# First mixer of a two-block model: division by the bound inside the head norm, norm scales per token, two tiles for the gated rows

**Profiler page.** One profiled execution on the slowest core, in us unless ns is written; L12 is line 12 of the kernel. 1 busy time (PEld: TensorE's weight loads), 2 busy tenths in 40 slices (PEclk: granted clock), 3 DMA queues, 4 the chain that ended last, 5 costly groups with the idle time before them and its releaser, 6 DMA issues.

```text
span 2341.0 us, 25524 instructions
## 1 busy us (share of the span) xinstructions
PE 2085.6 (89%) x10048; PEld 1523.4 (65%) x10048; DVE 945.5 (40%) x1144; ACT 669.5 (29%) x843; POOL 367.4 (16%) x354
## 2 busy tenths in 40 slices
PE   6997755787777778999989999999999999999997
PEld 5884542332223226888867888887788977888876
DVE  5428641000000004677765332334775434432333
ACT  3433220000000003566654221223222333221222
POOL 0000002000000000555541110111343101100100
PEclk9998777999999999999999999999999999999999
DMA  5220144999999995211112222223222322232220
GB/s 201 85 96 1 67 197 192 422 422 421 421 421 421 421 421 203 73 55 64 64 61 90 90 90 92 98 98 108 90 73 91 144 72 90 90 108 90 90 90 37
DMA packets 57639, 378.08 MB, mean 162 GB/s; under 512 B 8944, under 2 KB 9040, under 8 KB 13904
## 3 DMA queue, kind: packets, MB, share of 16 engines
q1 hardware_dynamic: 51120, 363.02, 39.6%
q0 software_dynamic: 6432, 13.83, 1.7%
HBM read 370.99 MB, written 15.26 MB: 165 GB/s over the span
## 4 chain that ended last, share of the span: by engine, by line
PE 63%; DMA 19%; DVE 9%; issue 5%; ACT 3%; POOL 1%; SPq 0%; DVEq 0%; POOLq 0%; ACTq 0%
PE bank L543 18%; PE bank L544 18%; PE bank L545 18%; DMA moe_w<-weights_in 17%; PE bank L762 3%; DVE o_tmp L2084 1%; DVE w_lo L1640 1%; POOL k_rot L2474 1%; PE bank L836 1%; PE bank L739 1%; DVE k_dec L2060 1%; PE bank L660 1%; DMA x_rows<-token_rows,slots 1%; PE bank L1129 1%; DVE tile L1757 1%
## 5 line engine op out<-in xcount | busy, mean ns | idle before, releaser
L543 PE MATMUL bank<-u_hi,w_hi 128*128 128x512 f32 x1216 | 488.6, 402 | 0.7 <-issue 0.7
L544 PE MATMUL bank<-u_lo,w_hi 128*128 128x512 f32 x1216 | 480.8, 395 | 0.0
L545 PE MATMUL bank<-u_hi,w_lo 128*128 128x512 f32 x1216 | 480.4, 395 | 0.0
L1640 DVE TENSOR_TENSOR w_lo<-raw,w_hi 128x2048 fp32r<-128x2048 f32 x96 | 231.7, 2413 | 285.7 <-ACT w_hi L1188 285.4
L739 PE MATMUL bank<-moe_w,xe 128*64 128x512 f32 x1088 | 259.3, 624 | 91.0 <-DMA moe_w<-weights_in 89.9
L543 PEld LDWEIGHTS bank<-u_hi,w_hi 128*128 128x128 f32 x1216 | 228.5, 188 | 57.2 <-issue 3.5
L544 PEld LDWEIGHTS bank<-u_lo,w_hi 128*128 128x128 f32 x1216 | 228.4, 188 | 55.6 <-issue 2.4
L545 PEld LDWEIGHTS bank<-u_hi,w_lo 128*128 128x128 f32 x1216 | 228.2, 188 | 55.8
L1188 ACT ACTIVATE w_hi<-raw 128x2048 fp32r<-128x2048 f32 x96 | 183.6, 1913 | 273.6 <-PE bank L545 272.7
L739 PEld LDWEIGHTS bank<-moe_w,xe 128*64 128x64 f32 x1088 | 90.5, 143 | 259.0 <-issue 258.8
L543 PE MATMUL bank<-w_hi,u_hi 128*128 128x256 f32 (+1 forms) x512 | 154.6, 302 | 12.5 <-DVE u_lo L1775 6.8
(11 more groups left out here) (406 smaller groups left out, 2752.5 us busy)
## 6 DMA issues: line engine op xcount, KB each, us to landing
moe_w<-weights_in SPq DMA_DIRECT2D x204, 1024.0 KB, 25.2
raw<-weights_in SPq DMA_DIRECT2D x128, 1024.0 KB, 4.8
y_pairs<-pair_rows SPq DMA_DIRECT2D x4, 1024.0 KB, 7.9
res<-x_in SPq DMA_DIRECT2D x1, 2048.0 KB, 7.9
token_rows<-xn POOLq DMA_DIRECT2D x1, 2048.0 KB, 8.7
v_rows<-vals SPq DMA_DIRECT2D x2, 1024.0 KB, 4.3
vals<-v_rows SPq DMA_DIRECT2D x2, 1024.0 KB, 6.9
out<-out_tile SPq DMA_DIRECT2D x4, 512.0 KB, 2.6
```

The source lines that it names most:

```text
L543: nc.tensor.matmul(out_ap, a_hi, b_hi, start=first, stop=False)
L544: nc.tensor.matmul(out_ap, a_hi, b_lo, start=False, stop=False)
L545: return nc.tensor.matmul(out_ap, a_lo, b_hi, start=False, stop=last)
L1640: nc.vector.tensor_tensor(w_lo[:, n % 2], raw[:, n % RAW], w_hi[:, n % 2].bitcast(F32), ALU.subtract) \
```

**Timings so far.**

| what | value |
|---|---|
| time, median of 3 runs | 2344.38 us (2342.97 to 2344.76) |
| time of the profiled execution | 2342.92 us |
| its span | 2341.0 us |
| busy over the span: PE, DVE, ACT, POOL | 89%, 40%, 29%, 16% |
| one turn of the mixer, 219.40 to 239.90 us: PE, DVE, ACT busy | 15.92, 19.95, 8.59 us |
| granted TensorE clock in that turn | 0.75 of full |
| last head, 239.90 to 264.00 us: PE, DVE, ACT busy | 11.48, 23.38, 6.59 us |
| granted TensorE clock there | 0.64 of full |

**Task.**

```python
def head_rms(x):
    return x * lax.rsqrt(jnp.mean(x * x, axis=-1, keepdims=True) + EPS)      # EPS = 1e-6

# mLSTM, 4 heads of 128 features
h = numer / jnp.maximum(jnp.abs(nq), jnp.exp(-m_t))[..., None]
h_m = jax.nn.sigmoid(o_pre) * h
y_m = head_rms(h_m) * g_mlstm_out
# gMLP, 8 groups of 64 features
mix = jnp.einsum('gts,bnsgc->bntgc', w_spatial * tri, vb) + b_spatial.T[:, :, None]
gated = u * mix
y_g = head_rms(gated) * g_gmlp_out
y = jnp.concatenate([y_m, y_g], axis=-1)
return jnp.einsum('bse,ed->bsd', y, w_out)
```

**Modification.** In the head norm the bound `den = max(|nq|, exp(-m))` is no longer divided by. With `n = numer * sigmoid`, the kernel computes `n / sqrt(mean(n*n) + eps * den*den)`; `den` is capped through `min(exp(-m), 1e18)`. The sums of squares now use the data as weights and a column of ones (or two columns of the 64-blocks) as the moving operand, so that the sums land with tokens on partitions, one to three columns per 128 tokens. Root and reciprocal work on these small columns. ScalarE then copies each reciprocal along 64 or 128 columns, and TensorE multiplies by the identity to bring it to features on partitions in banks 6 (gated) and 5 (head), where the final multiply reads it. The numerators wait for `yg_ready` and `ym_ready` in place of `h_root`. The gated rows `gm_a` have two tiles used in turn, and `gate_mixed` stands ahead of `norms` in VectorE's order. New semaphore names are further uses of existing semaphores with an offset.

```diff
 # TensorE
             def mixing(h):
                 if h:
-                    pe.wait_ge(gated_root, h)
+                    pe.wait_ge(gated_ready, h)
...
                 pe.wait_ge(s_weighted, 3 * h + 3)
                 if h:
-                    pe.wait_ge(h_root, h)
+                    pe.wait_ge(yg_ready, h)
+                    pe.wait_ge(ym_ready, h)
...
                 pe.wait_ge(gated_sq, h + 1)
-                nc.tensor.matmul(bank[7][:], cols(con, C_COLS, "blocks64"), gm_b[:], start=True, stop=True) \
-                    .then_inc(gated_ss, 1)
+                pe.wait_ge(den_ready, DEN_READY + h + 1)
+                for b in range(TB):
+                    mm = nc.tensor.matmul(bank[6][:, 2 * b:2 * b + 2], block(gm_b, b), cols(con, C_COLS, "blocks64")[:, 0:P:64],
+                                          start=True, stop=True)
+                mm.then_inc(gated_ss, 1)
                 if h + 1 < H1:
                     mixing(h + 1)
                 pe.wait_ge(h_sq, h + 1)
-                nc.tensor.matmul(bank[6][:], ones, ml_b[:], start=True, stop=True).then_inc(h_ss, 1)
+                for b in range(TB):
+                    nc.tensor.matmul(bank[5][:, b:b + 1], block(ml_b, b), ones[:, 0:1], start=True, stop=False)
+                    mm = nc.tensor.matmul(bank[5][:, b:b + 1], block(bound, b), eps, start=False, stop=True)
+                mm.then_inc(h_ss, 1)
+                pe.wait_ge(g_wide, G_WIDE + h + 1)
+                for b in range(TB):
+                    mm = nc.tensor.matmul(block(bank[6], b), block(gm_b, b), ident, start=True, stop=True)
+                mm.then_inc(g_spread, 1)
+                pe.wait_ge(h_wide, H_WIDE + h + 1)
+                for b in range(TB):
+                    mm = nc.tensor.matmul(block(bank[5], b), block(ml_b, b), ident, start=True, stop=True)
+                mm.then_inc(h_spread, 1)
 # ScalarE
                 if h:
-                    if h >= 2:
-                        act.wait_ge(y_lo_ready, 2 * h - 2)
                     act.wait_ge(num_ready, h)
-                    nc.scalar.activation(ml_a[:], bank[5][:], ACT.Abs).then_inc(nq_abs, 1)
+                    nc.scalar.activation(bound[:], bank[5][:], ACT.Abs).then_inc(nq_abs, 1)
...
                 if h:
+                    act.wait_ge(h_ready, h)
+                    nc.scalar.activation(ml_b[:], ml_a[:], ACT.Square)
+                    nc.scalar.activation(bound[:], bound[:], ACT.Square).then_inc(h_sq, 1)
                     act.wait_ge(gated_ss, h)
-                    nc.scalar.activation(gm_b[:], bank[7][:], ACT.Sqrt, scale=1.0 / 64, bias=eps).then_inc(gated_root, 1)
-                    act.wait_ge(h_ready, h)
-                    nc.scalar.activation(ml_b[:], ml_a[:], ACT.Square).then_inc(h_sq, 1)
+                    nc.scalar.activation(roots[:, 0:2 * TB], bank[6][:, 0:2 * TB], ACT.Sqrt, scale=1.0 / 64, bias=eps) \
+                        .then_inc(gated_root, 1)
                     act.wait_ge(h_ss, h)
-                    nc.scalar.activation(ml_b[:], bank[6][:], ACT.Sqrt, scale=1.0 / P, bias=eps).then_inc(h_root, 1)
+                    nc.scalar.activation(roots[:, 2 * TB:], bank[5][:, 0:TB], ACT.Sqrt, scale=1.0 / P).then_inc(h_root, 1)
+                    act.wait_ge(g_inverse, G_INVERSE + h)
+                    nc.scalar.activation(gm_b[:].rearrange("p (n c) -> p n c", c=64),
+                                         over_root[:, 0:2 * TB].unsqueeze(2).to_broadcast([P, 2 * TB, 64]), ACT.Copy) \
+                        .then_inc(g_wide, 1)
+                    act.wait_ge(h_inverse, H_INVERSE + h)
+                    nc.scalar.activation(ml_b[:].rearrange("p (b t) -> p b t", b=TB),
+                                         over_root[:, 2 * TB:].unsqueeze(2).to_broadcast([P, TB, P]), ACT.Copy) \
+                        .then_inc(h_wide, 1)
 # VectorE
             def head_output(h):
                 dve.wait_ge(nq_abs, h + 1)
-                chain(nc.vector.tensor_tensor(ml_a[:], ml_a[:], bank[6][:], ALU.max))
-                chain(nc.vector.reciprocal(ml_a[:], ml_a[:]))
-                chain(nc.vector.tensor_tensor(ml_a[:], bank[4][:], ml_a[:], ALU.mult))
-                nc.vector.tensor_tensor(ml_a[:], ml_a[:], so[:, h], ALU.mult).then_inc(h_ready, 1)
+                nc.vector.scalar_tensor_tensor(bound[:], bank[6][:], 1.0e18, bound[:], ALU.min, ALU.max).then_inc(den_ready, 1)
+                if h:
+                    dve.wait_ge(y_lo_ready, 2 * h)
+                nc.vector.tensor_tensor(ml_a[:], bank[4][:], so[:, h], ALU.mult).then_inc(h_ready, 1)

             def norms(h):
                 dve.wait_ge(gated_root, h + 1)
-                chain(nc.vector.reciprocal(gm_b[:], gm_b[:]))
-                nc.vector.scalar_tensor_tensor(gm_a[:], gm_a[:], cols(par1, P1_COLS, "g_gm")[:, h:h + 1], gm_b[:],
+                nc.vector.reciprocal(over_root[:, 0:2 * TB], roots[:, 0:2 * TB]).then_inc(g_inverse, 1)
+                dve.wait_ge(h_root, h + 1)
+                nc.vector.reciprocal(over_root[:, 2 * TB:], roots[:, 2 * TB:]).then_inc(h_inverse, 1)
+                mixed = gm_a[h % 2]
+                dve.wait_ge(g_spread, G_SPREAD + h + 1)
+                nc.vector.scalar_tensor_tensor(mixed[:], mixed[:], cols(par1, P1_COLS, "g_gm")[:, h:h + 1], bank[6][:],
                                                ALU.mult, ALU.mult).then_inc(yg_ready, 1)
-                dve.wait_ge(h_root, h + 1)
-                chain(nc.vector.reciprocal(ml_b[:], ml_b[:]))
-                nc.vector.scalar_tensor_tensor(ml_a[:], ml_a[:], cols(par1, P1_COLS, "g_ml")[:, h:h + 1], ml_b[:],
+                dve.wait_ge(h_spread, H_SPREAD + h + 1)
+                nc.vector.scalar_tensor_tensor(ml_a[:], ml_a[:], cols(par1, P1_COLS, "g_ml")[:, h:h + 1], bank[5][:],
                                                ALU.mult, ALU.mult).then_inc(ym_ready, 1)
...
                 if h < H1:
                     weigh_scores(h)
+                    gate_mixed(h)
                 if h:
                     norms(h - 1)
-                if h < H1:
-                    gate_mixed(h)
```

More of the change, by code:

```diff
@@ L170, in build @@
         r_f, r_i, r_e, r_sum = [place(f"row{n}", [T], at_a2 + (2 + n) * KB2) for n in range(4)]
-        ml_a, ml_b, gm_a, gm_b = [place(f"tile{n}", [T], at_a2 + (2 + n) * KB2) for n in range(4)]
+        ml_a, ml_b, gm_0, gm_b = [place(f"tile{n}", [T], at_a2 + (2 + n) * KB2) for n in range(4)]
+        gm_a = [gm_0, place("gm_1", [T], at_a + 15 * KB2)]
+        bound = place("bound", [T], at_a2 + 7 * KB2)
+        roots, over_root = [place(name, [3 * TB], at_a2 + 6 * KB2 + at) for name, at in (("roots", 512), ("over_root", 640))]
         g_col = place("g_col", [TB, H1], at_a2 + 6 * KB2)
@@ L400, in build @@
                              "y_lo_ready")]
+        den_ready, DEN_READY = rows_ready, 1
+        g_inverse, G_INVERSE = xs_ready, TB
+        h_inverse, H_INVERSE = in_conv, 8
+        g_wide, G_WIDE = soft_log, 1
+        h_wide, H_WIDE = qk_ready, 8
+        g_spread, G_SPREAD = gates_ready, 1
+        h_spread, H_SPREAD = in_ready, N_IN
         res1_ready = sem("res1_ready")
@@ L667, in _, with block @@
                     scores(h + 1)
+                def block(tile, b):
+                    return tile[:, b * P:b * P + P]
                 pe.wait_ge(gated_sq, h + 1)
-                nc.tensor.matmul(bank[7][:], cols(con, C_COLS, "blocks64"), gm_b[:], start=True, stop=True) \
-                    .then_inc(gated_ss, 1)
+                pe.wait_ge(den_ready, DEN_READY + h + 1)
[3 more added lines that the diff above has]
+                mm.then_inc(gated_ss, 1)
                 if h + 1 < H1:
@@ L674, in _ @@
                 pe.wait_ge(h_sq, h + 1)
-                nc.tensor.matmul(bank[6][:], ones, ml_b[:], start=True, stop=True).then_inc(h_ss, 1)
+                for b in range(TB):
[10 more added lines that the diff above has]
+                mm.then_inc(h_spread, 1)
             pe.wait_ge(y_lo_ready, 8)
-            pe.wait_ge(h_root, H1)
-            pe.wait_ge(gated_root, H1)
             for half in range(2):
@@ L1249, in _ @@
                 if h:
-                    if h >= 2:
-                        act.wait_ge(y_lo_ready, 2 * h - 2)
                     act.wait_ge(num_ready, h)
-                    nc.scalar.activation(ml_a[:], bank[5][:], ACT.Abs).then_inc(nq_abs, 1)
+                    nc.scalar.activation(bound[:], bank[5][:], ACT.Abs).then_inc(nq_abs, 1)
                     act.wait_ge(gated_ready, h)
-                    nc.scalar.activation(gm_b[:], gm_a[:], ACT.Square).then_inc(gated_sq, 1)
+                    nc.scalar.activation(gm_b[:], gm_a[(h - 1) % 2][:], ACT.Square).then_inc(gated_sq, 1)
                 if h < H1:
@@ L1261, in _ @@
                 if h:
+                    act.wait_ge(h_ready, h)
+                    nc.scalar.activation(ml_b[:], ml_a[:], ACT.Square)
```

(24 more changed lines are left out.)

**Outcome.** Run time stayed within half a per cent, down by 0.15%.

Timed again side by side, 17 runs each, the kernel before took 2343.26 us (median) and the changed one 2340.39 us (2336.1 to 2343.8). The medians lie 2.9 us apart; the ratio of the runs is 0.9985, 95% interval 0.9978 to 0.9992: slightly faster, by about 0.15%. The profiled execution took 2340.49 us, its span is 2338.7 us.

The account below looks back on a forecast made before the run. The prediction took VectorE to bound the kernel inside the first mixer; a longer chain between heads (+9 us) and a shorter end (−2) summed to about +7 us, 2351 us, 8 in 10 between 2342 and 2361.

Parts of the forecast that it names:

- VectorE bounds the turn before: Inside the first mixer VectorE was taken to bound the kernel, busy 19.95 of a head's 20.5 us.
- The chain becomes longer: Numerators to next numerators: waiting for both finished norms was to take about 15.3 us, three more; 9 us over three transitions.
- The length of the numerators: TensorE's numerators, 4.6 us before; a shrinking by 2 us per head was allowed only if TensorE kept its full clock.
- The sum of +9 and −2: Loss of 9 us in three head transitions, less nearly 2 us gained behind the last head: about +7 us.
- the strongest way to the other side: TensorE, with shorter pauses, keeps full clock: numerators shrink by 2 us, spreads by 1 us per head, giving 2342 us.
- The end behind the last head: From the last head's numerators to the last low part: 14 us instead of 15.7, a gain of nearly 2.
- The range: Total time for the changed kernel: 8 in 10 between 2342 and 2361 us, likeliest 2351.

**Why the prediction was wrong.**

The forecast was 2351 us, 7 us slower, with 2342 as the lower bound; measured were 2340.39 against 2343.26 us, a ratio of 0.9985 (0.9978 to 0.9992).

**The main cause of the outcome.** The change has two parts that work against each other. Moving the division into the norm takes a reciprocal of 3.35 us and a multiply of 0.7 us from VectorE, which was busy 19.9 of a turn's 20.45 us; alone in the kernel before, this part took the time to 2335.72 us, 7.6 us below it. Computing the scales per token and spreading them by TensorE takes VectorE further down, from 16.0 to 9.6 us, but puts a longer way into the loop from one head's numerators to the next; with the division put back into the changed kernel, so that this part stands alone, it took 2358.37 us, 15 us above the kernel before (10.5 us of it in the four heads). Together the two parts leave a gain of 3 us. With exactly the same work, but the spreads and final multiplies moved behind the next numerators, the kernel took 2333.31 us and its turns fell from 19.4–19.9 to 16.7 us: the wait of the numerators for finished norms is where the gain of the change went. The two parts don't add (−7.6 and +15 are not −3): taking the division out of the kernel before gained 2.4 us per turn, while putting it back into the changed kernel cost 2.8 us in the second turn and 5.4 in the third, 2.0 of these by slower numerators (4.40 us instead of 2.39).

**VectorE bounds the turn before: right.** With unused matmuls in TensorE's waits in the kernel before, the granted clock of its turns rose from 0.75 to 0.92 and 1.00 and the numerators fell from 4.6 to 2.4 us, and the turns still averaged 20.1 us, 19.8 of them VectorE busy. The Trainium skill, "Perfetto Trace Analysis", section "Identifying the Most-Contended Engine", takes occupancy as the measure for VectorE and ScalarE and not for TensorE. The trace agrees, if the occupancy is read in the turn (97%): over the whole span VectorE shows 40%.

**The chain becomes longer: right in kind, mis-sized.** Forecast was 15.3 us instead of 12.3 from the end of a numerator block to the next numerators, 9 us in three transitions. Measured were 14.4, 14.3 and 13.8 us, together 5.7 us more than before. The column sums were priced too high: 2 us for the gated norm measured 1.0, 4 us for the head norm 2.3 to 3.2; the mixing between them, priced at 1.64 us, took 1.0. Nor do the forecast's own parts give 15.3: behind the 3.8 us that the kernel before took from the end of the numerators to the new maximum they add up to 16.0 to 18.0 us, if none of them overlap, which would be 11 to 17 us in three transitions.

**The length of the numerators: the step that failed.** The sum of +9 and −2 kept the numerators at the 4.6 us read before, and left their shrinking to "the strongest way to the other side". In the second and third turn they took 2.39 us at a granted clock of 1.00 instead of 0.50 before, and with that their block of matmuls 5.6 us instead of 8.1: together 5 us less. A low clock cost nothing in the kernel before, where VectorE filled the turn, but once the loop ran through TensorE it counted. It could have been seen that 4.6 us is not a fixed price: the first numerators of the kernel before took 2.39 us in the very trace that the forecast read. The clock isn't the whole answer either: with the spreads off the loop the turns were 16.7 us with slow numerators (4.0 and 4.1 us).

**The end behind the last head: right.** Forecast was a gain of nearly 2 us (15.7 to 14); measured were 15.7 to 13.5. The last numerators, 4.22 instead of 4.60 us, and the output projection, 0.9 us shorter, were not in the sum.

**The range.** These sizes bring +5.7 for the chain, −4.2 for the blocks of numerator matmuls of all four heads (30.1 to 25.8 us) and −2.25 for the end: −0.8 us, against the forecast of +7. Of the difference of 7.8 us the numerators account for 4.2 and the chain, forecast at +9, for 3.3. The range began at 2342, which allowed for numerators at the full clock but not for a chain that was priced too high as well. The first numerators are a part that isn't the change's: they took 3.98 us instead of 2.39 in the profile after, behind the same instructions, and 3.9 to 4.1 us in four other profiled executions whose TensorE code up to there is the same. Without these 1.6 us the four heads would show −2.4 us.

What stays open: why the numerators ran at the full clock in the changed kernel (the pause right ahead of them was 0.93 us, and 0.87 before); why the changed kernel's runs scatter more (2336.1 to 2343.8 us) than those before, of which 15 of 17 lie between 2341.7 and 2344.8; and why the changed kernel with unused matmuls in TensorE's waits, whose profile shows the output projection 6.6 us earlier, had a median only 1.8 us lower. In that profile 4.2 us of the gain are lost behind the expert stage, where the code is the same.

**What to carry to other kernels.**

Before moving work off a saturated engine, follow the loop that remains when that engine is free, and put only what the next turn needs into it: a scale that is needed at the end of a head should not stand between its sum of squares and the next head's matmuls. Price the two halves of such a change apart, as one may pay for the other. And take the duration of TensorE's work, where it waits for others, as a range from its low to its full clock, not as the figure that it showed while it waited.

**What the runs showed of the hardware.**

A VectorE reciprocal of 128x512 float32 takes 3.35 us where a multiply of the same shape takes 0.69. The Trainium skill, "VectorE: DVE Perf Modes", section "First, the fixed hardware budget", describes it as an iterative divide with a repeat count of 8; the 4.9 times that the trace shows against an ordinary pass fit with that.

A float32 matmul with one moving column showed as two records, each with a weight load, at a pace of 0.11 us per record at the full clock and 0.21 at the low clock, so the sixteen records of a head's sum took 1.8 to 3.6 us. In the changed kernel the granted clock fell from 1.00 to 0.50 (1.2 GHz) in the midst of these column sums, with TensorE busy 2.76 of the 2.80 us ahead (212.80 to 215.60), and the spreads behind them still ran at it (2.08 us for 4 blocks; with the spreads behind the numerators the same matmuls took 1.16 us). Filling TensorE's waits did not prevent this fall: the clock of these turns stayed at 0.83.

Behind the expert stage, from the first matmul there to the end, the same code took between 1432.2 and 1438.8 us in the seven profiled executions, so one trace's span can't carry a difference of a few microseconds. Whether medians even this out isn't shown: the two executions with 1438.7 and 1438.8 us took within 0.1 us of their kernels' medians.
